# Transposing x before its norm, in halves of its columns, with the norm scale at the evictions, and slab products in two passes

**Profiler page.** The page is one execution under the profiler, slowest core; times in us unless marked ns, Lnnn a source line. Parts: engine busy times, 40 slices in busy tenths (PEclk is TensorE's granted clock), DMA queues, the critical chain, the costliest instruction groups (busy, mean ns, idle before and its releaser), DMA issues.

```text
span 1795.9 us, 21975 instructions
## 1 busy us (share of the span) xinstructions
PE 1702.0 (95%) x7992; PEld 1401.2 (78%) x7992; DVE 1326.1 (74%) x1128; ACT 1067.2 (59%) x930; POOL 72.0 (4%) x135
## 2 busy tenths in 40 slices
PE   8978999989988998699999999999999999999998
PEld 5766999877767876578878878788788788788786
DVE  5984666365465546369889888888888888898897
ACT  5443555344454446267667676677677676776675
POOL 0340000000000000070000000000000000000000
PEclk9987999999989999799999999999999999999999
DMA  7012556434423432359999989898999898998996
GB/s 286 24 32 80 174 188 242 164 122 161 150 84 141 158 120 74 109 212 354 344 340 359 344 345 364 329 343 333 351 368 336 342 363 336 347 364 344 347 357 261
DMA packets 67176, 453.08 MB, mean 252 GB/s; under 512 B 8498, under 2 KB 9010, under 8 KB 15795
## 3 DMA queue, kind: packets, MB, share of 16 engines
q1 hardware_dynamic: 65362, 451.61, 67.3%
q10 hardware_dynamic: 1762, 0.77, 0.2%
HBM read 451.30 MB, written 1.05 MB: 252 GB/s over the span
## 4 chain that ended last, share of the span: by engine, by line
PE 79%; DVE 10%; ACT 4%; DMA 4%; issue 2%; ACTq 0%; DVEq 0%; SPq 0%
PE acc L449 23%; PE acc L451 23%; PE acc L450 23%; DVE sb_w_lo L1138 5%; PE tb L446 4%; DMA sb_raw<-in_gate_up 3%; DVE sb_conv_t L1203 2%; PE tb L717 2%; ACT sb_w_hi L805 2%; PE tb L747 2%; PE acc L640 1%; PE tb L664 1%; PE tb L666 0%; DMA sb_bias_t<-in_bias 0%; DVE sb_scores L1316 0%
## 5 line engine op out<-in xcount | busy, mean ns | idle before, releaser
L1138 DVE TENSOR_TENSOR sb_w_lo<-sb_raw,sb_w_hi 128x2048 fp32r<-128x2048 f32 x433 | 977.0, 2287 | 184.7 <-ACT sb_w_hi L805 182.5
L805 ACT CAST sb_w_hi<-sb_raw 128x2048 fp32r<-128x2048 f32 x433 | 817.7, 1916 | 235.6 <-DMA sb_raw<-in_gate_up 98.8
L449 PE MATMUL acc<-sb_w_hi,sb_xs_hi 128*128 128x512 f32 x896 | 358.8, 400 | 8.9 <-DVE sb_w_lo L1138 6.1
L451 PE MATMUL acc<-sb_w_hi,sb_xs_lo 128*128 128x512 f32 x896 | 350.2, 391 | 0.0
L450 PE MATMUL acc<-sb_w_lo,sb_xs_hi 128*128 128x512 f32 x896 | 349.9, 390 | 0.0
L449 PE MATMUL acc<-sb_w_hi,sb_xt_hi 128*128 128x512 f32 (+1 forms) x672 | 250.5, 373 | 5.7 <-DVE sb_xt_lo L1172 4.1
L450 PE MATMUL acc<-sb_w_lo,sb_xt_hi 128*128 128x512 f32 (+1 forms) x672 | 247.6, 368 | 0.0
L451 PE MATMUL acc<-sb_w_hi,sb_xt_lo 128*128 128x512 f32 (+1 forms) x672 | 247.5, 368 | 0.0
L449 PEld LDWEIGHTS acc<-sb_w_hi,sb_xs_hi 128*128 128x128 f32 x896 | 168.6, 188 | 49.5 <-DVE sb_w_lo L1138 11.0
L451 PEld LDWEIGHTS acc<-sb_w_hi,sb_xs_lo 128*128 128x128 f32 x896 | 168.6, 188 | 36.0
L450 PEld LDWEIGHTS acc<-sb_w_lo,sb_xs_hi 128*128 128x128 f32 x896 | 168.8, 188 | 35.1 <-issue 1.9
(11 more groups left out here) (199 smaller groups left out, 1359.1 us busy)
## 6 DMA issues: line engine op xcount, KB each, us to landing
sb_raw<-in_gate_up SPq DMA_DIRECT2D x226, 1024.0 KB, 6.6
sb_raw<-in_down SPq DMA_DIRECT2D x112, 1024.0 KB, 6.8
sb_raw<-in_fixed SPq DMA_DIRECT2D x63, 1024.0 KB, 4.8
sb_raw<-in_fixed SPq DMA_DIRECT2D x32, 688.0 KB, 4.0
sb_bias_t<-in_bias SPq DMA_DIRECT2D x16, 384.0 KB, 3.1
sb_x<-in_x SPq DMA_DIRECT2D x1, 1024.0 KB, 5.3
out<-sb_x SPq DMA_DIRECT2D x2, 512.0 KB, 2.6
sb_gain_row<-in_ffn_norm ACTq DMA_DIRECT2D x1, 512.0 KB, 3.5
```

What stands on the lines that cost most here:

```text
L449: nc.tensor.matmul(o, hi_x, hi_w, start=start, stop=False)
L451: return nc.tensor.matmul(o, lo_x, hi_w, start=False, stop=stop)
L805: nc.scalar.copy(w_hi[:, s, :], raw[:, s, :]).then_inc(hi_done[s], 1)
L1138: V.tensor_tensor(w_lo[:, s, :], raw[:, s, :], w_hi[:, s, :].bitcast(f32), ALU.subtract).then_inc(lo_done[s], 1)
```

**Old kernel.**

| | us |
|---|---|
| median of 3 runs | 1791.72 |
| lowest and highest | 1787.08, 1796.49 |
| the profiled execution, time | 1797.72 |
| its span in the profile | 1795.9 |
| TensorE busy (matmul) | 1702.0 (95%) |
| VectorE busy | 1326.1 (74%) |
| ScalarE busy | 1067.2 (59%) |
| mean granted TensorE clock | 0.971 |

**Task.**

```python
def rmsnorm(x, g):
    y = x * lax.rsqrt(jnp.mean(x * x, axis=-1, keepdims=True) + EPS)
    return y * g

x = x + conv_module(x, ...)                                      # layer 0
x = x + (silu(rmsnorm(x, g0) @ w_gate) * (rmsnorm(x, g0) @ w_up)) @ w_down   # 1024 -> 2752 -> 1024
k, v = split(rmsnorm(x, kv_norm) @ w_kv)                         # 3 groups x 16 heads x 64
k = rmsnorm(k, k_norm)                                           # per head
q = rmsnorm(rmsnorm(x, attn_norm) @ w_q, q_norm)                 # per head
x = x + attention(q, k, v) @ w_o
h = rmsnorm(x, g1)
top_val, top_idx = lax.top_k(h @ w_router, 2)
x = x + sum_over_the_two_experts(softmax(top_val)[e] * swiglu(h, w_gate[e], w_up[e], w_down[e]))
```

**Patch.**

- After the residual addition of a column half (512 columns), x itself is transposed, not the normalised x. The transposes of the first half stand ahead of the block's last slab product or, at the projections, behind the first slab of the second column half; the second half's come after the first slab of the next block.
- The gain, which is one factor for each column of x, still enters with the split. The norm's scale, one factor for each token, is applied at the evictions: in the silu and the product of the FFN, in the copy of v, and in the router's logits. For q and k, which are normed per head, EPS times the mean square of x replaces EPS.
- At the projections the transposed x is kept in SBUF (x_t). The later changes of gain are split from it, with no transposes; the one for the keys' gain is done while the last slabs of the queries are multiplied.
- The FFN takes its slabs in the order gate, up (first half of the rows), gate, up (second half); the down projection runs one column half after the other (12 slabs, 11 before); the first four projection slabs are interleaved. A shorter slab is split only in its width.
- A slab product takes first all hi-by-hi and lo-by-hi products, after hi_done, and then, after lo_done, the hi-by-lo products. This holds for the expert slabs as well.
- The router's weights are multiplied by the gain, h_tok is formed after the choice of experts, and the table load for the exponential stands earlier.

```diff
...
-            def three(o, hi_x, lo_x, hi_w, lo_w, start, stop):
-                nc.tensor.matmul(o, hi_x, hi_w, start=start, stop=False)
-                nc.tensor.matmul(o, hi_x, lo_w, start=False, stop=False)
-                return nc.tensor.matmul(o, lo_x, hi_w, start=False, stop=stop)
             def slab_mm(i, k0, k, n, first, last, outs, xh=xt_hi, xl=xt_lo, rows=None):
                 s, use = i % RING, i // RING
+                wh, wl = slab_view(w_hi, s, k, n), slab_view(w_lo, s, k, n)
+                held = [slice(0, P if rows is None else rows[kk]) for kk in range(k)]
+                pe.wait_ge(hi_done[s], use + 1)
+                for kk, r in enumerate(held):
+                    for tok, col, o in outs:
+                        nc.tensor.matmul(o, xh[r, k0 + kk, tok], wh[r, kk, col], start=first and kk == 0, stop=False)
+                        nc.tensor.matmul(o, xl[r, k0 + kk, tok], wh[r, kk, col], start=False, stop=False)
                 pe.wait_ge(lo_done[s], use + 1)
-                wh, wl = slab_view(w_hi, s, k, n), slab_view(w_lo, s, k, n)
-                for kk in range(k):
-                    r = slice(0, P if rows is None else rows[kk])
+                for kk, r in enumerate(held):
                     for tok, col, o in outs:
-                        ins = three(o, xh[r, k0 + kk, tok], xl[r, k0 + kk, tok], wh[r, kk, col], wl[r, kk, col],
-                                    first and kk == 0, last and kk == k - 1)
+                        ins = nc.tensor.matmul(o, xh[r, k0 + kk, tok], wl[r, kk, col], start=False, stop=last and kk == k - 1)
                 ins.then_inc(slab_used[s], 1)
                 return ins
...
+            def x_transposes(event, c, res):
+                pe.wait_ge(res_done, res)
+                for pair in range(2 * c, 2 * c + 2):
+                    for kk in range(2):
+                        for b in range(NB):
+                            k = 2 * pair + kk
+                            ins = transpose(tb[:, pair, kk * SEQ + b * P:kk * SEQ + b * P + P], x[:, b, k * P:k * P + P])
                     ins.then_inc(xt_tr, 1)
...
...
-            def residual_product(s0, event, with_row=False):
+            def residual_product(s0, event, tr_event, res, with_row=False):
...
+                        if c and kh:
+                            x_transposes(tr_event, 0, res)
                         ins = slab_mm(s0 + 2 * c + kh, 4 * kh, 4, 512, not with_row and kh == 0, kh == 1, blocks(2 * c, 512))
...
             def ff_transposes(d):
...
...
-            pe.wait_ge(res_done, 2)
-            to_xt(E_FFN, z_b)
             for c in range(FF_CHUNKS):
                 i = S_FFN + 4 * c
                 if c:
                     pe.wait_ge(ff_silu, c)
-                for kh in range(2):
-                    if c == 0:
-                        pe.wait_ge(xt_lo_done, 4 * E_FFN + 2 * kh + 2)
-                    slab_mm(i + kh, 4 * kh, 4, FF_COLS, kh == 0, kh == 1, blocks(0, FF_COLS))
+                else:
+                    pe.wait_ge(xt_lo_done, 4 * E_FFN + 2)
+                slab_mm(i, 0, 4, FF_COLS, True, False, blocks(0, FF_COLS))
+                if c:
+                    pe.wait_ge(ff_act, c)
+                else:
+                    x_transposes(TR_FFN, 1, 2)
+                slab_mm(i + 1, 0, 4, FF_COLS, True, False, blocks(2, FF_COLS))
+                if c == 0:
+                    pe.wait_ge(xt_lo_done, 4 * E_FFN + 4)
                 if c == FF_CHUNKS - 1:
                     for d in range(3):
                         ff_transposes(d)
-                if c:
-                    pe.wait_ge(ff_act, c)
-                for kh in range(2):
-                    slab_mm(i + 2 + kh, 4 * kh, 4, FF_COLS, kh == 0, kh == 1, blocks(2, FF_COLS))
-            halves = [(slice(P * b, P * b + P), slice(512 * c, 512 * c + 512), acc[:, 2 * c + b, :]) for c in range(2) for b in range(NB)]
+                slab_mm(i + 2, 4, 4, FF_COLS, False, True, blocks(0, FF_COLS))
+                slab_mm(i + 3, 4, 4, FF_COLS, False, True, blocks(2, FF_COLS))
             n_down = FF_KC // 2
-            for d in range(n_down):
-                if d + 3 < n_down:
-                    ff_transposes(d + 3)
-                pe.wait_ge(fft_lo, d + 1)
-                if d == 0:
-                    pe.wait_ge(ff_act, FF_CHUNKS)
-                slab_mm(S_DOWN + d, 2 * d, 2, D, d == 0, d == n_down - 1, halves, actt_hi, actt_lo,
-                        [P, P if d < n_down - 1 else FF_TAIL])
-            pe.wait_ge(res_done, 4)
+            for c in range(2):
+                for g in range(DOWN_KG):
+                    held = [min(P, FF - k * P) for k in range(4 * g, min(4 * g + 4, FF_KC))]
+                    if c == 0:
+                        for d in range(2 * g + 3, min(2 * g + 5, n_down)):
+                            ff_transposes(d)
+                        pe.wait_ge(fft_lo, min(2 * g + 2, n_down))
+                    if g == 0:
+                        pe.wait_ge(ff_act if c else ff_silu, FF_CHUNKS)
+                    slab_mm(S_DOWN + DOWN_KG * c + g, 4 * g, len(held), 512, g == 0, g == DOWN_KG - 1, blocks(2 * c, 512), actt_hi, actt_lo, held)
+                    if c and g == 0:
+                        x_transposes(TR_QKV, 0, 3)
...
             def project(half):
-                for m in range(9):
+                event = E_QKV + 2 * half
+                for i, (m, kh) in enumerate(qkv_order(half)):
                     mm = 9 * half + m
-                    event = E_QKV + 2 * half + (m == 3)
-                    if m in (0, 3):
-                        if m == 3:
-                            pe.wait_ge(pr_t, 6 * half + 2)
-                        to_xt(event, z_c)
-                    if m >= 2:
+                    if m >= 2 and kh == 0:
                         if m - 2 < 6:
                             pe.wait_ge(pr_kn, 6 * half + m - 1)
                         else:
                             pe.wait_ge(pr_sq, mm - 1)
-                    for kh in range(2):
-                        if m in (0, 3):
-                            pe.wait_ge(xt_lo_done, 4 * event + 2 * kh + 2)
-                        slab_mm(S_KVQ + 2 * mm + kh, 4 * kh, 4, 512, kh == 0, kh == 1, blocks(2 * (mm % 2), 512))
-                    if 1 <= m <= 6:
+                    if m in (0, 3):
+                        pe.wait_ge(xt_lo_done, 4 * (event + (m == 3)) + 2 * kh + 2)
+                    slab_mm(S_KVQ + 18 * half + i, 4 * kh, 4, 512, kh == 0, kh == 1, blocks(2 * (mm % 2), 512))
+                    if half == 0 and i == 0:
+                        x_transposes(TR_QKV, 1, 4)
+                    if kh and 1 <= m <= 6:
                         head_transposes(half, m - 1)
...
                 probs_transposes(n0 + nu - 1)
...
-            residual_product(S_WO, E_O)
-            pe.wait_ge(z_done, E_O + 1)
-            pe.wait_ge(xt_lo_done, 4 * (E_O + 1))
-            for pair in range(4):
-                for kk in range(2):
-                    for b in range(NB):
-                        k = 2 * pair + kk
-                        ins = transpose(tb[:, pair, kk * SEQ + b * P:kk * SEQ + b * P + P], h_tok[:, b, k * P:k * P + P])
-            ins.then_inc(xt_tr, 1)
-            pe.wait_ge(ht_done, 1)
-            for b in range(NB):
-                for k in range(KC):
-                    ins = nc.tensor.matmul(acc[:, b, 0:NE], h_t[:, k, b * P:b * P + P], router[:, k, :],
-                                           start=k == 0, stop=k == KC - 1)
+            residual_product(S_WO, E_O, TR_H, 5)
+            x_transposes(TR_H, 1, 6)
+            pe.wait_ge(router_scaled, 1)
+            for c in range(2):
+                pe.wait_ge(ht_done, 2 * c + 2)
+                for b in range(NB):
+                    for k in range(4 * c, 4 * c + 4):
+                        ins = nc.tensor.matmul(acc[:, b, 0:NE], h_t[:, k, b * P:b * P + P], router[:, k, :],
+                                               start=k == 0, stop=k == KC - 1)
             ins.then_inc(rt_mm, 1)
...
+                pe.wait_ge(h_done, 1)
...
             def expert_slab(slot_use, xh, xl, k0, k, n, first, last, outs):
                 s, use = slot_use
-                pe.wait_ge(lo_done[s], use + 1)
                 wh, wl = slab_view(w_hi, s, k, n), slab_view(w_lo, s, k, n)
+                pe.wait_ge(hi_done[s], use + 1)
                 for kk in range(k):
                     for col, o in outs:
-                        ins = three(o, xh[:, k0 + kk, :], xl[:, k0 + kk, :], wh[:, kk, col], wl[:, kk, col],
-                                    first and kk == 0, last and kk == k - 1)
+                        nc.tensor.matmul(o, xh[:, k0 + kk, :], wh[:, kk, col], start=first and kk == 0, stop=False)
+                        nc.tensor.matmul(o, xl[:, k0 + kk, :], wh[:, kk, col], start=False, stop=False)
+                pe.wait_ge(lo_done[s], use + 1)
+                for kk in range(k):
```

(229 more changed lines are left out.)

74 lines of the change are left out of this document (33 added, 41 removed).

**Outcome.** Faster: a run takes 3.0% less time than it did.

The changed kernel takes 1742.25 us (median of 4 runs, 1741.86 to 1746.5) against 1794.11 us for the kernel before in the same comparison (1787.08 to 1800.2): a ratio of 0.9702, with a 95% interval of 0.9671 to 0.9732. In a second comparison it took 1744.77 us against 1802.62, 0.9688 (0.9645 to 0.9731). The profiled execution spans 1740.2 us (1795.9 before), at a mean granted clock of 0.981 (0.971).

The account below looks back on a forecast made before the run. TensorE was taken to bound the kernel, with gains in the holes between stages and the half clock after them. The terms sum to 52 us, less 4 kept back, giving 1744 us, range 1730 to 1762.

Parts of the forecast that it names:

- FFN and projections: At the first FFN and the projections, TensorE's idle time and half-speed work around the transposes go: 12 and 8 us.
- The two switches from the queries' gain to the keys': Inside the projections, gain switches need no transposes; each costs most of an 8 us window, 15 us saved together.
- The third rebuild of the split x: Between attention and the projections' second half: hidden, but its ScalarE and VectorE work precedes the first softmax; 1 to 2 us net.
- Router: At the router, products without the norm before them finish in about 8 us, less 1.5 for token scaling: 11 us saved.
- Early start of the expert slabs: In the expert stage, starting a slab after its high part may take 4 of the 6.3 us that products wait.
- A reserve of 4 us for new waits: 4 us kept back for new waits between the split work of ScalarE and VectorE and the earlier slab products.
- The way to no gain: A second semaphore wait inside each of 432 slabs breaks TensorE's stream by 0.12 us, costing 52 us; time near 1795 us.

Follow-up runs that it names:

- the second run of the changed kernel: The changed kernel itself, run again with nothing altered, in a second comparison: 1744.77 us, ratio 0.9688 to the kernel before.

**Why the prediction was right, and where two of its steps missed.**

The forecast was 1744 us; measured were 1742.25 and, in a second comparison, 1744.77. That the total is so close is partly luck: one term came out 10 us too small, and several others, with a loss that no term had, came out too large. The cause of the outcome is in two parts. The larger part, about 36 of 52 us, is that TensorE no longer stands still between the blocks: with nothing changed but the order and the waits inside each slab product (two passes), the kernel before went only from 1801.39 to 1785.59 us (ratio 0.991), and its holes of 7.2 us at the FFN, 6.3 at the projections and 3.6 at the first switch of gain stayed, while the whole change gives 0.970. The smaller part, 13 to 14 us, is the start of each expert slab on its high part: without it in the experts, the changed kernel takes 1755.33 us and its seven jobs behind the first 13.2 us more.

1. **FFN and projections: the hole of 11 and of 10 us, with the half clock behind it, goes (12 and 8 us forecast).** Right. The stretch through the FFN got 10.8 us shorter, in both profiles of the changed kernel. The windows after the change show TensorE busy throughout at a clock of 1.00. Two parts of the change do this at the FFN: with the first half's transposes put behind the last product, and the norm still off the path, the stretch was 4.0 us longer, so the rest, about 7 us, goes to the other parts: the norm off the path, the second half's transposes behind the first product of the next block, and the new order of slabs. No run separated these. The stretch with the projections' hole and the first switch of gain went from 64.2 to 51.2 us, and with that switch's transposes put back it took 55.7, so the projections' part is about 8.5 us.

2. **The two switches from the queries' gain to the keys', inside the projections, cost most of 8 us each (15 together).** The mechanism was right, the size was a little high. With the transposes of x put back at both switches, the trace showed 4.5 and 7.3 us for them (6.1 and 7.3 against the second run of the changed kernel). The second switch is free in the changed kernel. The first still has a wait. VectorE's timeline of the changed kernel (start us, us, what):

```profile
384.88 4.49 DVE L1229 TENSOR_TENSOR sb_w_lo<-sb_raw,sb_w_hi 128x2048 fp32r<-128x2048 f32 x2 [1.37 <-ACT sb_w_hi L834]
...
389.29 3.25 DVE L1269 SCALAR_TENSOR_TENSOR sb_xt_lo<-sb_x_t,sb_cols,sb_xt_hi 128x256 fp32r<-128x256 f32 x8
```

   VectorE splits two weight slabs before it comes to the low part of x, and TensorE, done at 389.23, starts at 391.06. From 392.2 to 395.2 its products come 0.43 us apart, nearly twice the step of 0.227 us at full clock. In the second run of the changed kernel the same 1.8 us of idle is there, but the clock stays at 1.00.

3. **The third rebuild of the split x, between the first attention and the second half of the projections, is hidden, 1 to 2 us net.** Wrong in sign: it came out as 2.2 us lost. Its work moved in front of the first softmax, and this was priced too low. ScalarE and VectorE before the change:

```profile
482.98 1.01 ACT L957 COPY sb_v_tok<-acc 128x1024 f32<-128x1024 f32 x1 [9.87 <-PE acc L451]
484.01 1.28 ACT L997 ACT_TABLE_LOAD   x1
...
485.08 0.56 DVE L1316 TENSOR_TENSOR sb_scores<-acc,sb_bias_t 128x384 f32<-128x384 f32 x1 [16.22 <-PE acc L640]
```

   And after:

```profile
461.89 1.26 ACT L1037 ACTIVATE sb_v_tok<-acc,sb_small 128x512 f32<-128x512 f32 x2 [9.61 <-PE acc L482]
463.05 3.29 ACT L893 ACTIVATE sb_xt_hi<-sb_x_t,sb_cols 128x256 fp32r<-128x256 f32 x8
463.98 3.27 DVE L1269 SCALAR_TENSOR_TENSOR sb_xt_lo<-sb_x_t,sb_cols,sb_xt_hi 128x256 fp32r<-128x256 f32 x8 [16.02 <-ACT sb_xt_hi L893]
466.36 1.28 ACT L1081 ACT_TABLE_LOAD   x1
467.18 0.55 DVE L1437 TENSOR_TENSOR sb_scores<-acc,sb_bias_t 128x384 f32<-128x384 f32 x1
```

   The first scores are taken 5.3 us after the copy of v begins, where it was 2.1: 3.2 us lost. What holds them up is VectorE's split, which ends at 467.2 us while TensorE's first scores had long been started, at 463.3. The table load for the exponential now stands behind ScalarE's split, but it ends at 467.64 us and the exponential starts at 468.34, after the maximum, so it is still hidden. The Trainium skill, in "ScalarE: Activation LUTs", section "What ACT_TABLE_LOAD costs", gives about 1283 ns for the load; the 1.28 us in both traces agree.

   The saving before the second half is there: from the attention's last copy to the first product it takes 0.4 us instead of 3.7. But the stretch that holds it got only 1.0 us shorter, for the attention in it began at half clock. The windows of its first 17 us, before and after (span; busy us and count of PE, PEld, DVE, ACT, POOL; clock, DMA share, GB/s):

```profile
484.00:501.00 17.00, 15.72 (x91) 11.81 (x92) 12.60 (x25) 10.75 (x19) 0.00 (x0) 1.00 0.21 70
```
```profile
466.00:483.00 17.00, 15.22 (x46) 10.79 (x47) 12.90 (x26) 7.25 (x15) 0.00 (x0) 0.53 0.23 69
```

   TensorE idles 1.5 and 2.3 us around its first scores there. All six profiles of kernels with the split in front of this softmax have a clock of 0.50 to 0.57 in these 17 us, and both profiles of kernels without it have 1.00. That the split brings the half clock about is likely, but not shown: no run took it away alone.

4. **Router: products done about 8 us after the last residual, less 1.5 for the tokens' scaling (11 forecast).** Right: 11.1 us. The products end 8.2 us after the residual's start, where they ended 20.8 us after it, and the scaling adds 1.4 us on the way to the first pick.

5. **Early start of the expert slabs: 4 us.** This is the step that was mis-sized; it was 13 to 14. The mechanism was the one named, as two runs show: with the expert slabs back to one pass, and with two passes that both wait for the low part, the changed kernel takes 1755.33 and 1755.59 us. The error lies in the row that was read: 6.3 us of idle before the first product of a tile, in matmul records. Matmuls overlap in these records (each lasts about 390 ns and starts 227 ns after the last), so a wait shorter than the overlap leaves no idle time there. The weight loads, 188 ns long, do not overlap with each other, and they show it. The groups by form, PEld, from 780 to 1785 us before the change (busy, mean ns; idle before):

```profile
L449 PEld LDWEIGHTS acc<-sb_w_hi,sb_xs_hi 128*128 128x128 f32 x888 | 166.8, 188 | 46.3 <-DVE sb_w_lo L1138 11.0 <-issue 2.7
...
L449 PEld LDWEIGHTS acc<-sb_w_hi,sb_aet_hi 128*128 128x128 f32 x447 | 83.9, 188 | 22.7 <-DVE sb_w_lo L1138 6.0
```

   And from 740 to 1735 us after it:

```profile
L754 PEld LDWEIGHTS acc<-sb_w_hi,sb_xs_hi 128*128 128x128 f32 x888 | 166.8, 188 | 35.2 <-issue 1.9
...
L754 PEld LDWEIGHTS acc<-sb_w_hi,sb_aet_hi 128*128 128x128 f32 x448 | 84.1, 188 | 17.3
```

   Every load has about 39 ns of idle time before it in the steady stream; what matters is the excess: 46.3 + 22.7 before, 35.2 + 17.3 after, 16.5 us. Before the change, 17 us were put down to w_lo by name. The Trainium skill, in "Perfetto Trace Analysis", section "Identifying the Most-Contended Engine", says that the busy share of matmuls is not a good measure of how close a kernel is to its roofline, as pipelined instructions look smaller in the trace, and points to the busy share of the weight loads. Before the change these shares are 95% and 78% here, and the waits part in the same way: 17 us in the rows of the weight loads against 7.3 (6.3 + 1.0) in those of the matmuls.

6. **A reserve of 4 us for new waits.** They came, as 3.2 us at the first scores and 1.8 us of idle at the first switch; the expert stage's 10 us more than forecast made up for them, for the switches, for the half clock in the first attention and for 2.6 us lost before the first residual. The total of 48 us against 52 measured is thus closer than its terms.

7. **The way to no gain: a second semaphore wait in each slab breaks the stream.** It does not: the jobs last 124.86 us with it and 126.8 without (mean), and where the low part is there, products follow at the same 0.227 us.

**What to carry to other kernels.**

When the two halves of a split operand are made by two engines, one behind the other, order the products so that those which need only the first half come first; with both passes behind the wait for the second half the changed kernel loses 13 us again, so it is the early start, not the order by itself, that pays. A norm whose scale is one factor for each row of the output can leave the path between two blocks, and what is left of the transposes and the split can be laid beside the last products; but ask what the moved work now stands in front of, here the first softmax, whose scores came 3.2 us later. To price waits of a pipelined engine, take the period of a repeating job or the idle time of the weight loads, since waits shorter than a matmul's overlap are missing from the matmul rows.

**What the runs showed of the hardware that was not expected.**

The same attention code took very different times, and what differs with them is the granted clock. From the second half's first scores to the first residual of the output projection, windows (same form as above) before the change, after it, and in the second run of the changed kernel:

```profile
660.00:725.00 65.00, 58.61 (x305) 42.98 (x304) 43.95 (x72) 34.53 (x62) 0.00 (x0) 0.95 0.29 99
```
```profile
632.00:694.00 62.00, 55.62 (x307) 41.28 (x306) 44.19 (x72) 36.80 (x64) 0.00 (x0) 1.00 0.36 118
```
```profile
629.00:702.00 73.00, 66.69 (x312) 48.25 (x311) 44.48 (x72) 37.10 (x64) 0.00 (x0) 0.84 0.30 100
```

The stretch lasts 65.6, 62.3 and 72.5 us at mean clocks of 0.95, 1.00 and 0.84, with TensorE far from full in all three: there it issues small products and waits in between for the softmax. In the two runs of the changed kernel the two stretches just before it took the same time to 0.1 us (34.5 and 59.4), so nothing ahead of it was found that sets them apart; what starts the half clock in one of them stays open. The other profiles of this stretch fall on the same values: 62.3 us in two, 65.3 and 65.5 in two, 72.5 in one. This is a spread of 10 us that no line of the change makes, and it hides effects of 4 to 5 us, such as the place of the transposes, from the times. The same goes for the 2.6 us by which the first residual came later after the change (151.6 against 149.0 us): the second run of the very same kernel has it at 149.3 us.
